# Where the activated hidden rows of an expert block are kept: PSUM or SBUF

## What was changed

The output of gelu goes to a buffer of two slots in SBUF, in place of two PSUM banks. The multiply by the gates then reads and writes SBUF only, and so do the rounding and the subtraction. The number of instructions, their shapes and their waits stay as they are. The space in SBUF was reserved already.

```diff
@@ PeerExperts.__init__
         self.gates = chip.at(G_GATES, N, NKEYS)
+        self.gelu = chip.at(G_GELU, 2, N)
@@
-    def hidden(self, r):
-        return self.chip.ps[:, 2 + r % 2, 0:N]
@@ act
-                copy(self.hidden(r), c.ps[:, r % 2, 0:N], ACT.Gelu).then_inc(self.gelu_ready.sem, 1)
+                copy(self.gelu[:, r % 2, :], c.ps[:, r % 2, 0:N], ACT.Gelu).then_inc(self.gelu_ready.sem, 1)
@@ act
-                copy(self.parts[0][:, r % 2, :], self.hidden(r), ACT.Copy).then_inc(self.act_rounded.sem, 1)
+                copy(self.parts[0][:, r % 2, :], self.gelu[:, r % 2, :], ACT.Copy).then_inc(self.act_rounded.sem, 1)
@@ dve
-                gelu = self.hidden(r)
+                gelu = self.gelu[:, r % 2, :]
                 dve.wait_ge(self.gelu_ready.sem, self.gelu_ready.at(b + 1))
                 v.tensor_tensor(gelu, gelu, self.gates[:, :, bass.ds(b, 1)].rearrange("p t a -> p (t a)"), ALU.mult)\
                     .then_inc(self.gated.sem, 1)
```

## The computation

```python
def peer_ffn(z, wq, subkeys, u_tab, v_tab):
    ...
        expert = i1 * PEER_NKEYS + i2
        gate = jax.nn.softmax(score, axis=-1)
        h = jnp.einsum('thkd,td->thk', u_tab[expert], zb).astype(jnp.float32)
        act = (gate * jax.nn.gelu(h, approximate=False)).astype(zb.dtype)
        return jnp.einsum('thk,thkd->td', act, v_tab[expert])
```

## Baseline

| what | value |
|---|---|
| median of 3 runs | 5388.49 us (5359.05 to 5392.4) |
| the profiled execution's own time | 5392.4 us |
| its span in the trace | 5390.6 us |
| TensorE busy, share of the span | 4787.6 us, 89% |
| GpSimd busy | 3158.4 us, 59% |
| VectorE busy | 1958.9 us, 36% |
| ScalarE busy | 1913.8 us, 36% |
| multiply by the gates (line 2539) | 256 times, mean 626 ns |
| subtract (line 2542) | 256 times, mean 425 ns |

### Profiler output for the unedited kernel

How to read it: one execution, slowest core, us unless ns; L and a number is a source line. 1 busy time by engine, 2 the same in 40 slices (tenths; PEclk the granted TensorE clock), 3 DMA queues, 4 the chain that set the end, 5 groups by cost and what they waited for, 6 DMA issues and landing times.

```text
span 5390.6 us, 78578 instructions
## 1 busy us (share of the span) xinstructions
PE 4787.6 (89%) x30280; PEld 4220.5 (78%) x30280; DVE 1958.9 (36%) x3244; ACT 1913.8 (36%) x2791; POOL 3158.4 (59%) x1554
## 2 busy tenths in 40 slices
PE   6899999969999989898883899999898865999999
PEld 2587777727778879887872799999887863899998
DVE  6410221082110432345569511111355569311112
ACT  5322332162223234332132444444431232444443
POOL 6444144484434458651168888887650369888886
PEclk9999999999999989887797999999987888999999
DMA  8322122272223235440030255444430130355553
GB/s 311 117 94 89 53 78 94 95 272 86 87 85 110 86 110 180 148 168 1 9 141 0 86 179 179 179 179 179 160 141 1 41 108 0 120 179 178 179 179 139
DMA packets 92440, 649.40 MB, mean 120 GB/s; under 512 B 9824, under 2 KB 14048, under 8 KB 14432
## 3 DMA queue, kind: packets, MB, share of 16 engines
q1 hardware_dynamic: 87120, 634.25, 32.9%
q10 hardware_dynamic: 5136, 12.49, 0.6%
HBM read 642.50 MB, written 4.19 MB: 120 GB/s over the span
## 4 chain that ended last, share of the span: by engine, by line
PE 74%; DVE 12%; POOL 8%; issue 4%; ACT 2%; POOLq 0%; ACTq 0%; DVEq 0%
PE ps L238 22%; PE ps L239 21%; PE ps L237 21%; POOL ring_rest L253 4%; POOL arena L2372 3%; PE ps L1334 1%; PE ps L477 1%; DVE arena L506 1%; DVE arena L1963 1%; PE ps L1302 1%; ACT rounded L224 1%; PE ps L1650 1%; DVE arena L492 1%; PE ps L1697 1%; PE ps L887 1%
## 5 line engine op out<-in xcount | busy, mean ns | idle before, releaser
L253 POOL TENSOR_TENSOR ring_rest<-ring,rounded 128x1024 fp32r<-128x1024 f32 x1104 | 2737.6, 2502 | 1666.7 <-ACT rounded L224 1368.7
L237 PE MATMUL ps<-part,rounded 128*128 128x256 f32 (+1 forms) x5760 | 1838.2, 319 | 119.5 <-DVE part L499 63.5
L238 PE MATMUL ps<-part,rounded 128*128 128x256 f32 (+1 forms) x5760 | 1846.5, 321 | 0.0
L239 PE MATMUL ps<-part,ring_rest 128*128 128x256 f32 (+1 forms) x5760 | 1829.7, 318 | 0.0
L237 PEld LDWEIGHTS ps<-part,rounded 128*128 128x128 f32 x5760 | 1097.3, 190 | 217.9 <-issue 63.1
L238 PEld LDWEIGHTS ps<-part,rounded 128*128 128x128 f32 x5760 | 1102.4, 191 | 78.2
L239 PEld LDWEIGHTS ps<-part,ring_rest 128*128 128x128 f32 x5760 | 1093.8, 190 | 75.3
L224 ACT ACTIVATE rounded<-ring 128x1024 fp32r<-128x1024 f32 x672 | 671.1, 1050 | 796.5 <-PE ps L239 708.9
L2509 ACT ACTIVATE rounded<-ring 128x1024 fp32r<-128x1024 f32 x504 | 532.1, 1056 | 400.7 <-DMA ring<-in_weights 393.3
L238 PE MATMUL ps<-x_parts,rounded 128*128 128x256 f32 x2304 | 667.3, 290 | 0.0
L237 PE MATMUL ps<-x_parts,rounded 128*128 128x256 f32 x2304 | 654.4, 284 | 12.2 <-DVE x_parts L499 11.0
(11 more groups left out here) (324 smaller groups left out, 4656.9 us busy)
## 6 DMA issues: line engine op xcount, KB each, us to landing
ring<-in_weights SPq DMA_DIRECT2D x600, 1024.0 KB, 4.8
arena<-bias_scratch ACTq DMA_DIRECT2D x2, 2048.0 KB, 8.7
bias_scratch<-arena ACTq DMA_DIRECT2D x1, 3072.0 KB, 8.7
x<-in_x SPq DMA_DIRECT2D x1, 2048.0 KB, 20.4
arena<-in_keys ACTq DMA_DIRECT2D x2, 1024.0 KB, 4.7
arena<-in_bias_in SPq DMA_DIRECT2D x1, 1216.0 KB, 8.3
arena<-in_cst SPq DMA_DIRECT2D x1, 1216.0 KB, 21.8
arena<-in_expo ACTq DMA_DIRECT2D x1, 1024.0 KB, 5.4
```

The lines of the kernel that those rows point to most:

```text
L237: mm(out, w[0], a[0], start=start, stop=False)
L238: mm(out, w[0], a[1], start=False, stop=False)
L239: return mm(out, w[1], a[0], start=False, stop=stop)
L253: eng.tensor_tensor(c.ring_rest[:, slot, half], c.ring[:, slot, half], c.rounded[:, (self.s0 + r) % ROUNDED, half].bitcast(F32), ALU.subtr ...
```

## Measured

The changed kernel took 5428.12 us (median of four runs, 5416.47 to 5430.32) against 5390.19 us for the kernel before (median of four, 5359.05 to 5392.4), or 38 us more. The profiled execution of the changed kernel took 5416.47 us, its span was 5414.7 us. All its lines are numbered higher: the multiply by the gates is L2550, the subtraction L2553, the rounding of the product L2505, the rounding of weights L2520, and GpSimd's rests are L266.

A forecast was written before the change was run, and what follows sets the result against it. The prediction took TensorE's matmuls to bound the expert stages, with slack in the changed chain and idle time on GpSimd absorbing any effect. The terms summed to 0 us, giving 5386 us, between 5352 and 5408.

The forecast's parts named there:

- TensorE sets the pace of the expert stages: Expert stages: TensorE busy all 100 of 100 us, 821 matmuls, 5.85 us per block of 48, untouched by the change.
- The multiply or gelu may get 0.1 or 0.2 us shorter or longer by reading SBUF: Expert blocks: such a shift moves nothing at the end; only each layer's first and last block show it, under 1 us.
- GpSimd loses the time, and has 1.07 us of idle time a block to lose it in: Expert blocks: VectorE's two operations cost GpSimd's weight rests about 0.45 us, against 1.07 us idle, so the pace holds.
- slow case: Expert blocks: VectorE's operations, stretched to about 1.1 us, stop GpSimd entirely; it needs 7.0 us a block, about 5680 us.
- The chain has 1.9 us of slack: Gelu to subtraction: the subtraction ends at 3306.19, the down matmuls needing it come at 3308.07, so small shifts cost nothing.
- within 1%: Whole kernel: chance 0.89 for a time within 1%, 0.07 for slower and 0.04 for faster by over 1%.
- Most of the chain is ScalarE's own weight rounding between its two steps: Gelu to subtraction, 3302.41 to 3306.19: most of this length is ScalarE's weight rounding; the multiply takes 0.62 us.

The follow-up runs named there:

- the first comparison: The changed kernel (gelu's output in SBUF) run against the kernel before: 5428.12 against 5390.19 us, ratio 1.0082.

## Looking back

### Why the prediction was wrong

The prediction said no change, 5386 us between 5352 and 5408. Measured were 5428.12 us, slower by 0.8%. The main cause is that GpSimd holds back the subtraction, which takes 2.4 us in place of 0.42 us once both of its inputs are in SBUF, so that TensorE waits for it. The subtraction is part of a loop through the reload of a weight buffer, and this loop became longer than the matmuls: 11.98 us for two blocks, against 11.7 us.

- **TensorE sets the pace of the expert stages.** Right for the kernel before: 821 matmuls in 100 us with no wait. In the changed kernel there are 803, and the longest loop no longer consists of matmuls alone.
- **The multiply or gelu may get 0.1 or 0.2 us shorter or longer by reading SBUF.** This step failed, by a factor of ten. VectorE operations with both inputs in SBUF are held back by the operation that GpSimd is running, in which it computes the weight rests: the multiply went from 626 to 2094 ns and the subtraction from 425 to 2383 ns. With GpSimd's long reads of SBUF replaced by a short one and a fill, the same VectorE operations took 625 and 486 ns and the loss was gone (5335.28 us, ratio 0.9946). With GpSimd's operations cut in two, the subtraction fell from 2432 to 1326 ns, and the loss was gone too (5335.5 us, ratio 0.9969).
- **GpSimd loses the time, and has 1.07 us of idle time a block to lose it in.** The prediction saw the contention, in the gates stage, where a GpSimd operation took 1056 ns in place of 606, but charged it to the wrong engine. GpSimd's operation grew by only 0.09 us, from 2410 to 2502 ns; VectorE's grew by 1.5 and 2.0 us. Of GpSimd's two operations in a block the first took 2.41 to 2.43 us, and only the second, which starts before the held subtraction has ended, 2.57 to 2.61 us. In the blocks read, VectorE's operation starts while one of GpSimd's is running, and ends a fixed time behind it: 0.28 us for the subtraction, in the changed kernel and with GpSimd's operations cut in two, and 0.48 to 0.49 us for the multiply. So the stretch is what is left of GpSimd's operation. At 3305 us a weight half that ScalarE has rounded releases GpSimd, and then ScalarE needs 0.40 us to round the product: GpSimd starts 0.26 us ahead of the subtraction and takes 2.41 us. In its slow case the prediction did stretch VectorE's operations, to 1.1 us, but added this to GpSimd's time and not to the chain. That 1.1 us was VectorE's own row of the gates stage, and the spread there was a sign that VectorE loses time too: the same shape took 684 ns at its shortest and 1096 ns at the median.

```profile
L2357 DVE TENSOR_TENSOR arena<-cst,arena x256: 684/1096/1100, 2893.5 to 4612.7; 128x512 f32<-128x512 f32 x128
```

- **The chain has 1.9 us of slack.** The number was right, its use was not: it was set against a change of 0.2 us and not of 2.0 us. The subtraction alone used it up. The subtraction closes a loop over two blocks (free buffer, reload 5.0 us, two roundings, subtraction, down matmuls) that came to 11.98 us, against 11.7 us of matmuls before. With only the subtraction reading SBUF, the kernel took 5423.71 us, ratio 1.0126. With that kernel's reload split in halves, so that the rounding could begin about 1 us sooner, it took 5352.83 us, ratio 0.9992, though the subtraction still took 2429 ns. That the loss stayed within 1%, as the prediction held likely, is luck: the stretch happened to be just longer than the slack, and a block took only 0.13 us more.
- **Most of the chain is ScalarE's own weight rounding between its two steps.** Misread. Of the 3.78 us from gelu's start to the subtraction's end this rounding took 1.06 us, and ScalarE's wait for the reloaded weights 1.64 us (the row below, of the kernel before). This wait ties the chain to the reload, and the prediction left it out. It is also why the multiply's stretch costs nothing, since the multiply runs while ScalarE waits and rounds: with the multiply alone reading two inputs from SBUF it took 2335 ns, TensorE never waited for VectorE in the 500 us read, and the kernel took 5361.46 us, ratio 1.0014.

```profile
3304.41 1.06 ACT L2509 ACTIVATE rounded<-ring 128x1024 fp32r<-128x1024 f32 x1 [1.64 <-DMA ring<-in_weights]
```

- **The slow case would be 5680 us, with GpSimd needing 7.0 us a block.** GpSimd's operations took 2 x 2.5 = 5.0 us a block, and it never set the pace. VectorE's operations were stretched to 2.1 and 2.4 us on average and not to 1.1 us, and the loss came through the chain, on an engine that had looked 82% idle.

The Trainium skill, SBUF — State Buffer, section "Who interferes with whom", states that a VectorE instruction with two SBUF inputs contends with a GpSimd instruction that reads SBUF, not with one that only writes it, and that of the two "the second one to issue **fully blocks**" (section "Summary: rules for kernel authors"). This case agrees: 2.43 us for a subtraction that starts 0.26 us behind a GpSimd operation of 2.41 us, a median of 1.33 us with operations of 1.39 us, and 0.48 us for one that starts 0.20 us before the end of a short read and then runs beside a fill. GpSimd's operation took 2.4 us in the kernel before; a stall of up to that length, on VectorE's side, is more than the 1.9 us of slack.

### What to carry to other kernels

Before an operand of VectorE is moved from PSUM to SBUF, look at what GpSimd runs beside it: with both inputs in SBUF a 0.42 us operation took 2.4 us here, and a PSUM input was what kept it free. Price such a stall by the length of the other engine's single operation, charge it to whichever starts second, and set it against the slack at the point where the slowed operation's result is needed, not against idle shares. Where slack is measured, follow the loop that holds it, here through a buffer's reload: shorter operations on the other engine, or an earlier start of the chain, each gave the time back.

### What the runs showed of the hardware that wasn't expected

TensorE ran the same matmuls at two paces under the same granted clock of 1.00 (2.4 GHz). The windows from 4670 to 5300 us, in the second expert layer, of the kernel before and then of the changed kernel in which GpSimd reads little from SBUF and fills the rest with zeros:

```profile
4670.00:5300.00 630.00, 630.00 (x5157) 630.00 (x5156) 113.04 (x215) 283.73 (x430) 513.15 (x215) 1.00 0.50 179
```

```profile
4670.00:5300.00 630.00, 630.00 (x5352) 630.00 (x5351) 123.62 (x224) 300.60 (x446) 278.94 (x447) 1.00 0.52 186
```

TensorE is busy throughout in both, but one matmul takes 630 / 5157 = 0.1222 us in the first and 630 / 5352 = 0.1177 us in the second. Over two layers of 128 blocks of 48 matmuls the difference would be 55 us, about the spread of the kernel before (5328.32 to 5394.11 us in one set of 19 runs). Wherever TensorE waited for nothing, a layer kept one pace: each 100 us read within it had 820 or 821 matmuls, or else 849 to 852. The first layer of that second kernel ran at the slow pace, 821 matmuls from 3300 to 3400 us, so it is no property of the edit. In the kernel with the change the quick pace shows after a wait, with 0.118 us between matmuls from 3308.67 to 3313.97 us, and yet a block takes 5.98 us, as the loop sets it.

So the size of the loss hangs on the pace of the kernel before: 0.13 us a block against a layer at 821 matmuls in 100 us, and by estimate 0.34 us against one at 851 (48 x 100 / 851 = 5.64 us a block). Both layers of the kernel before ran at the slow pace in the trace of the first comparison. That the two kernels with changed GpSimd operations (5335.5 and 5335.28 us) come out faster than the kernel before, and that the subtraction alone cost a ratio of 1.0126 where the whole change cost 1.0082, is put down to this and not shown; what selects the pace was not tried and stays open.
